# x's later pieces on the weights' queue, unit 6 split with units 4 and 5, and a Silu of a zero at the start of ScalarE

**Trace summary.** The page is one execution under the profiler, slowest core; times in us unless marked ns, Lnnn a source line. Parts: engine busy times, 40 slices in busy tenths (PEclk is TensorE's granted clock), DMA queues, the critical chain, the costliest instruction groups (busy, mean ns, idle before and its releaser), DMA issues.

```text
span 341.4 us, 5364 instructions; the slowest of 8 cores (340.9 to 341.4 us)
## 1 busy us (share of the span) xinstructions
PE 330.8 (97%) x1994; PEld 273.5 (80%) x1994; DVE 270.9 (79%) x366; ACT 222.5 (65%) x328; POOL 47.0 (14%) x64
## 2 busy tenths in 40 slices
PE   7889999999999999999999999999999999999994
PEld 7879999999999999999936656677456665686892
DVE  0269977777777666578698998999999999897985
ACT  0478766666766654453457796985588878888740
POOL 0012301111141201054100910000000000000060
PEclk9999999999999999999999999999999999999998
DMA  7999999999889899766079999999599999999931
GB/s 178 306 343 336 342 298 328 319 352 331 258 248 337 233 222 348 261 175 200 19 237 273 322 341 332 343 317 325 188 277 327 336 350 340 311 313 347 335 76 33
DMA packets 27801, 95.23 MB, mean 279 GB/s; under 512 B 3768, under 2 KB 4824, under 8 KB 27708
## 3 DMA queue, kind: packets, MB, share of 16 engines
q1 hardware_dynamic: 26600, 91.83, 83.8%
q0 software_dynamic: 448, 2.23, 2.6%
q10 hardware_dynamic: 728, 0.83, 0.9%
HBM read 94.27 MB, written 0.61 MB: 278 GB/s over the span
## 4 chain that ended last, share of the span: by engine, by line
PE 77%; DVE 14%; DMA 4%; ACT 1%; issue 1%; SPq 1%; DVEq 0%; ACTq 0%
PE psum L1157 25%; PE psum L1156 12%; PE psum L1162 10%; PE psum L1163 10%; PE psum L1164 10%; DVE split_lo L790 8%; DMA raw<-in_w 4%; PE psum L1154 2%; PE psum L1175 2%; PE psum L1277 2%; PE psum L1155 1%; SPq L463 1%; PE psum L1196 1%; DVE bn L907 1%; DVE tok L903 1%
## 5 line engine op out<-in xcount | busy, mean ns | idle before, releaser
L790 DVE TENSOR_TENSOR split_lo<-raw,split_hi 128x1024 fp32r<-128x1024 f32 x161 | 196.1, 1243 | 39.8 <-ACT split_hi L580 39.0
L580 ACT ACTIVATE split_hi<-raw 128x1024 fp32r<-128x1024 f32 x161 | 168.5, 1055 | 35.6 <-PE psum L1164 19.2
L1157 PE MATMUL psum<-x,split_hi 128*128 128x392 f32 x280 | 84.1, 362 | 0.0
L1156 PE MATMUL psum<-x,split_lo 128*128 128x196 f32 x280 | 71.5, 255 | 0.0
L1156 PEld LDWEIGHTS psum<-x,split_lo 128*128 128x128 f32 x280 | 53.4, 191 | 0.0
L1157 PEld LDWEIGHTS psum<-x,split_hi 128*128 128x128 f32 x280 | 52.7, 188 | 0.0
L1162 PE MATMUL psum<-split_hi,x 128*68 128x512 f32 (+2 forms) x130 | 50.2, 386 | 0.1
L1163 PE MATMUL psum<-split_hi,x 128*68 128x512 f32 (+2 forms) x130 | 49.4, 380 | 0.0
L1157 PE MATMUL psum<-hid,split_hi 128*128 128x392 f32 x168 | 49.4, 362 | 0.0
L1164 PE MATMUL psum<-split_lo,x 128*68 128x512 f32 (+2 forms) x130 | 49.2, 379 | 0.0
L1156 PE MATMUL psum<-hid,split_lo 128*128 128x196 f32 x168 | 42.7, 254 | 0.0
(11 more groups left out here) (230 smaller groups left out, 395.0 us busy)
## 6 DMA issues: line engine op xcount, KB each, us to landing
raw<-in_w SPq DMA_DIRECT2D x172, 512.0 KB, 11.1
ln_rows<-in_ln_rows POOLq DMA_DIRECT2D x1, 1088.0 KB, 13.4
raw<-in_w SPq DMA_DIRECT2D x4, 256.0 KB, 9.3
consts<-in_consts POOLq DMA_DIRECT2D x1, 657.0 KB, 6.8
act<-in_x ACTq DMA_DIRECT2D x3, 198.0 KB, 10.6
grp_w<-in_grp_w POOLq DMA_DIRECT2D x1, 256.0 KB, 9.1
out_y<-tok SPq DMA_DIRECT2D x2, 128.0 KB
act<-in_x ACTq DMA_DIRECT2D x2, 99.0 KB, 4.9
```

Source lines behind the costliest of these rows:

```text
L580: s.activation(split_hi[:, i % SPLITS], raw[:, u % RING], ACT.Copy).then_inc(hi_done, 1)
L790: v.tensor_tensor(split_lo[:, i % SPLITS], raw[:, unit_of(i) % RING], split_hi[:, i % SPLITS], ALU.subtract).then_inc(lo_done, 1)
L1156: pe.matmul(part, lo, x[:, 0, :], start=False, stop=False)
L1157: return pe.matmul(both, hi, x, start=False, stop=last)
```

**Timings so far.**

| | before |
|---|---|
| median of 3 runs | 362.81 us (344.01, 363.4, 362.81) |
| the profiled execution | 343.22 us, its span 341.4 us |
| busy share of the span: TensorE, VectorE, ScalarE | 97%, 79%, 65% |
| chain that ended last | PE 77%, DVE 14%, DMA 4% |
| TensorE's waits for x among the native matmuls (waits, 0 to 30 us) | 1.8 us in 2 waits |
| first matmul of a native unit, of unit 4, 5, 6 (timeline) | 5.08, 18.36, 20.99, 24.95 us |

**Reference program.**

```python
h1 = layer_norm(ALPHA * x + 0.5 * ((silu(x @ w1) * (x @ w3)) @ w2))        # FFN 1, the part the change acts in
h2 = layer_norm(ALPHA * h1 + mixer(h1))
y  = layer_norm(ALPHA * h2 + 0.5 * ((silu(h2 @ w1b) * (h2 @ w3b)) @ w2b))
```

**Patch.** x goes in six pieces instead of five (blocks 2 and 3 apart, with their weights). Only the first two are issued by ScalarE; the others by SyncE, each ahead of its native weights. `START` splits unit 4 in halves and units 5 and 6 whole. ScalarE begins with a Silu of one zero per partition.

```diff
-LOAD_K = ((0, 1), (1, 2), (2, 4), (4, 6), (6, KD))
+LOAD_K = ((0, 1), (1, 2), (2, 3), (3, 4), (4, 6), (6, KD))
-FIRST_SPLITS = 2
-START = [(u, k0, k1) for u in range(NATIVE, NATIVE + FIRST_SPLITS) for k0, k1 in HALF_UNITS]
+FIRST_SPLITS = 3
+START = [(NATIVE, k0, k1) for k0, k1 in HALF_UNITS] + [(NATIVE + i, 0, KD) for i in range(1, FIRST_SPLITS)]
+XQ = 2
-        table = sb("table", [P, 4])
+        table = sb("table", [P, 5])
         @block.sync
-            for c0, c1 in LOADS:
+            for n, (c0, c1) in enumerate(LOADS):
+                if XQ <= n < len(LOAD_K):
+                    k0, k1 = LOAD_K[n]
+                    sp.dma_start(act[:, k0:k1, :], x_piece(n)).then_inc(x_in[n], 16)
                 sp.dma_start(flat(raw)[:, c0:c1], w_flat[P * c0:P * c1].rearrange("(p c) -> p c", p=P)) \
                     .then_inc(load_in(c1), 16)
         @block.scalar
-            for n, (k0, k1) in enumerate(LOAD_K):
+            for n in range(XQ):
+                k0, k1 = LOAD_K[n]
                 s.dma_start(act[:, k0:k1, :], x_piece(n)).then_inc(x_in[n], 16)
+            s.wait_ge(warm, 1)
+            s.activation(table[:, 4:5], prod[:, 0, 0:1], ACT.Silu)
...
-                if (u not in WHOLE or 0 < u < NATIVE) and u not in SPLIT_FIRST:
+                if (u not in WHOLE or 1 < u < NATIVE) and u not in SPLIT_FIRST:
                     split_unit(ahead(u))
         @block.vector
-                    if n not in WHOLE or 0 < n < NATIVE:
+                    if n not in WHOLE or 1 < n < NATIVE:
                         split_unit(ahead(n))
```

**Outcome.** Change in run time: +0.61%.

The changed kernel took 345.87 us (median of 8 executions, 345.15 to 363.86); the kernel before took 344.06 us (median of 8, 343.02 to 363.41). The ratio is 1.0061, with a 95% interval of 1.0036 to 1.0087: 0.6% slower, small but clear of the noise. The executions at about 363 us, three of the kernel before and two of this one (in these, two cores had a mean clock of 0.91), are left out of the ratio.

A forecast was written before the change was run, and what follows sets the result against it. It took the start, before unit 7, as bound by the weights' landing and VectorE's order. Unit 6 0.35 us later, or a 0.65 us gain if loads land 1 us earlier, meant no change: 343.2 us, range 341.5 to 363.

The forecast's parts named there:

- hold back the copy: Before unit 5: VectorE copies unit 0 out behind unit 6's split, so unit 5 gets its bank at 22.9 us, not 20.8.
- the idle before unit 6: TensorE's 1.41 us wait before unit 6, said to turn into a wait before unit 5.
- TensorE's waits for x among the first units: In the native blocks at the start: some of their 1.8 us of waits for x would be lost.
- the sum of about nothing: Start of unit 6: 0.35 us later, or a 0.65 us gain with earlier loads; both below 0.3% of the span.
- the loads were to land about 1 us earlier: Loads at the start: about 1 us earlier if x is no longer interleaved from a second queue; sum a 0.65 us gain.
- Unit 5 then runs 2.4 us and unit 6 follows without idle at 25.3 us: TensorE after unit 5 gets its bank at 22.9 us: unit 6 begins 0.35 us later than before.
- The path to slower that was named: SyncE's five additional issues and smaller packets land units 5 and 6 3 us later: near 347 us; slower by over 2%: 0.03.
- The path to faster that was named: Both gaps, before units 5 and 6, stay closed: near 340.5 us; faster by over 2%: 0.03.

**Why the prediction was wrong.**

**The main cause.** The change made the kernel 0.6% slower because VectorE now splits unit 6 (a unit is 128 x 1024 weights) ahead of copying unit 0 out of its PSUM bank. Unit 5 needs that bank, so TensorE idled 0.18 to 2.73 us before unit 5, and behind this idle its granted clock fell to 0.50 on two of the eight profiled cores. Those two cores ended at 343.3 and 342.5 us, the six others at 340.7 to 341.5, and the time is that of the slowest core. With the copy put ahead of unit 6's split and the rest of the change kept, the kernel took 342.40 us against 344.23 for the kernel before on the same chip (0.9946): the other parts of the change are a gain of about half a per cent there, which the order on VectorE turned into a loss.

**What held.** The prediction said that START (the list of splits made before the steady loop), with unit 6 in it, would hold back the copy, that the idle before unit 6 would become one before unit 5, and that unit 5 would begin at 22.9 us instead of 20.8: it began at 21.75 to 23.04 us, 22.3 in the mean (before: 20.74 to 21.27). It put unit 6 at 25.3 us: on the six cores that kept their clock it was 24.15 to 25.10, and their spans moved by -0.5 to +0.5 us. TensorE's waits for x among the first units fell as it said, from 0.9 to 2.5 us on each core to 1.0 or less. As a shift of waiting time alone the sum of about nothing was right, though one term of it was not: the loads were to land about 1 us earlier, and unit 5's split began only 0.2 us earlier in the mean.

**The step that failed** is "Unit 5 then runs 2.4 us and unit 6 follows without idle at 25.3 us". On the two cores whose clock fell, unit 5 took 3.83 us (23.04 to 26.87) and 3.95 us (22.10 to 26.05), so 1.4 to 1.55 us more. The prediction priced an idle by its length alone. The beginning of the fall, on core 5 (timeline):

```profile
22.10 0.42 PE L1161 MATMUL psum<-x,split_hi 128*128 128x392 f32 x1 [1.83 <-DVE gate_sum L803]
...
22.56 0.45 PE L1164 MATMUL psum<-x,split_hi 128*128 128x392 f32 x1
...
22.97 0.58 PE L1164 MATMUL psum<-x,split_hi 128*128 128x392 f32 x1
```

The matmul of 392 columns, 0.36 us at full clock, goes to 0.58: here the clock falls while unit 5 is already running. On core 2, behind the longer idle, unit 5's first matmul already took 0.67 us. The Trainium skill ("TensorE: Matmul & The Clock Gate", Part 1) says that the array's clock goes to half, 1.2 GHz, when TensorE has been idle for a while, and comes back once it has been busy; the trace agrees on the level (0.50) and on the return (0.98 from 26 to 29 us).

**The second omission** is that the metric is a maximum over cores. In the six executions of the change that the ratio counts (48 cores), 21 cores had a mean clock of 0.993 or less and ended at 342.2 to 345.2 us (mean 343.0); the 27 others ended at 340.6 to 342.2 (mean 341.1). Each of the six had at least two such cores, and every core of the chip was among them at some time. That they fell to 0.50 is shown in the profiled execution only, and a low mean clock alone doesn't prove it: on the chip on which most of the variants were timed, the kernel before has 81 of 192 cores at 0.993 or less, mostly cores 2 and 3, though they lose less (mean 341.8 us, the others 341.0). In the profiled executions the slowest span went from 341.4 to 343.3 us, by the same 1.9 us that lie between the two groups of cores, and the time from 343.22 to 345.42 us.

**A part outside the span.** The time grew by 0.3 us more than the slowest span. The time less the slowest span is 1.75 to 1.84 us in all 37 executions of the kernel before that were taken beside the variants, 1.79 to 1.88 with START alone put back, and 2.11 to 2.25 in all 42 executions of the kernels with unit 6 in START, also with the copy moved ahead. So a part of the loss, about 0.1% of the time, goes with START and neither with the clock nor with the wait; what it is stays open.

**How much is the clock and how much the wait.** With the 2.40 and 2.32 us that units 5 and 6 took on the cores that kept their clock, the wait alone would have begun unit 7 on core 2 at 27.76 us, 0.9 us later than before, and the fall added 1.4; on core 5 it would have begun 0.5 us earlier than before, and the fall added 1.6 (estimates from the timelines). With three matmuls of no use, 0.83 us, put into the wait, unit 5 began as late as with the change (21.85 to 22.98 us), the time was that of the kernel before (0.9995, 0.9983 to 1.0007), and in eight of nine executions no core ended above 342.2 us, where each execution of the change had one at 342.9 or more. So the wait takes back the gain of the other parts (0.9946 to 0.9995), and the fall makes a loss of it (to 1.0061). The change was not timed again beside this variant; the last step goes through the ratio of each to the kernel before. With six such matmuls the idle and the fall to 0.50 were gone from the trace, but on a chip with a lower clock throughout, where the ratio (0.9986, 0.9942 to 1.0031) settles nothing.

**The path to slower that was named**, that SyncE's additional issues and smaller packets make units 5 and 6 land later, wasn't it: with all of that kept and START alone put back the kernel took 342.46 us (0.9943), and with x's pieces alone put back (five, all issued by ScalarE) it stayed slower (1.0030). Unit 5's split began at 17.4 to 19.1 us with the change, at 18.0 to 18.6 before: more spread, and not later in the mean (18.0 against 18.2).

**The path to faster that was named**, both gaps closed, was priced at 340.5 us; closing them took one copy moved ahead, and measured 342.40 us on a chip where the kernel before is at 344.23. The shares of x's move and of the Silu in that gain are open.

**What to carry to other kernels.**

When work is moved ahead on an engine that also frees buffers, look at which frees now stand behind it: the wait moves to whoever takes the buffer next, and here one copy put ahead of one split turned a loss of 0.6% into a gain of 0.5%. Price an idle of TensorE by what it may do to the clock behind it, and not by its length alone; and where the slowest of several cores counts, take the cost of a mishap nearly whole as soon as some cores meet it in every execution. Compare the cores as well as the time: a baseline can have lowered cores of its own, and a part of the time can lie outside the span.

**What the runs showed of the hardware that was not expected.**

- The length of the idle alone didn't tell whether the clock fell: not after 2.15 us (core 1, with the change), but after 1.83 (core 5) and, with the three matmuls in the wait, after 1.74 us (core 1) and not after 1.70 (core 2). The idle of up to 1.41 us before unit 6 in the kernel before's slowest core left the clock at 1.00.
- The fall can come while the matmuls are running again: unit 5 began at 22.10 us on core 5 and its matmuls slowed at 22.6 to 23.0; with the three matmuls, core 1 began at 22.77 and still read 1.00 to 24 us, then 0.51.
- There is a level between the two, 0.81, that came under full load, with no idle right before it: with x's pieces put back, cores 2 to 7 went to it between 18 and 21 us, busy without a break from 16 us on, while cores 0 and 1 stayed at 1.00. The Trainium skill ("TensorE: Matmul & The Clock Gate", Part 1) names a peak-current limiter of 13/16 that takes a whole die once three of its cores run dense matmuls. The level agrees (13/16 is 0.81); that a whole die goes together doesn't, since cores 2 and 3 went and cores 0 and 1 of the same die didn't.
- A load of ScalarE's table took 1.28 us at 10.26 and at 20.94 us before the change (core 5) and at 1.68 us with it (core 2), and one load served the Silu and the splits behind it: with the Silu of a zero first, none came again before the Silu at 23.01.
